# Transposing half of the normalised input by DMA instead of on TensorE, with its loads moved up

## The diff under test

For tiles 8 to 15 of x (groups 2 and 3) the TensorE transposes and the copies out of PSUM are dropped; SyncE issues a transposing transfer for each, from the normalised tile into `xnT`, in units 4, 5, 8 and 9. TensorE waits for those transfers ahead of units 8 and 12. VectorE's `x_norm` of tiles 12 to 15 waits for the transfers of tiles 8 to 11, which read the same four buffers. Tiles 10 to 15 of x are loaded two in each of units 2, 3 and 4, in place of one in each of units 2 to 7.

```diff
--- before.py
+++ after.py
@@ -175,6 +175,7 @@
     d_g4b = [sem("d_g4b%d" % i) for i in range(NRG)]
     d_y = [sem("d_y%d" % i) for i in range(NYB)]
     d_tr = [sem("d_tr%d" % i) for i in range(2)]
+    d_xt = sem("d_xt")
     d_h = [sem("d_h%d" % i) for i in range(NT)]
 
     s_ident, s_zero = sem("s_ident"), sem("s_zero")
@@ -400,10 +401,23 @@
             for f in range(NPH):
                 sp.dma_start(out=g4_rows(m % NRG, f, 0), in_=gt[m % NRG][:, f, 0:GSW]).then_inc(d_g4[m % NRG], 16)
 
+        def xn_tr(n):
+            sp.wait_ge(s_xn, n + 1)
+            c0 = NMETA + (n - 1) * 128
+            sp.dma_start_transpose(out=xnT[:, :, c0:c0 + 128], in_=xn_x[(n - 1) % 4]).then_inc(d_xt, 16)
+
         for m in range(NU):
             copy_g(m)
-            if m < 8:
+            if m < 2:
                 load_x(8 + m)
+            elif m < 5:
+                load_x(6 + 2 * m)
+                load_x(7 + 2 * m)
+            for t in X_AT:
+                if m in (X_AT[t] + 1, X_AT[t] + 2):
+                    n = 4 * t + 1 + 2 * (m - X_AT[t] - 1)
+                    xn_tr(n)
+                    xn_tr(n + 1)
         sp.wait_ge(s_xn, NT + 1)
         sp.dma_start(out=gain_a[:, :], in_=gains_d[2:3, :].partition_broadcast(128)).then_inc(d_ga, 16)
         sp.dma_start(out=gain_b[:, :], in_=gains_d[1:2, :].partition_broadcast(128)).then_inc(d_gb, 16)
@@ -529,8 +543,10 @@
 
         for m in range(NU):
             cc, tg = m % 4, m // 4
-            if cc == 0:
+            if cc == 0 and tg < 2:
                 pe.wait_ge(s_xT, 4 * tg + 5)
+            elif cc == 0:
+                pe.wait_ge(d_xt, 64 * (tg - 1))
             if tg == 0:
                 pe.wait_ge(d_wb[2 * cc], 16)
                 glu_meta(cc, 0, s_bvm)
@@ -539,10 +555,6 @@
                 pe.wait_ge(d_wb[2 * cc + 1], 16)
                 glu_meta(cc, 1, s_bgm)
             glu_g(m)
-            for t in X_AT:
-                if m == X_AT[t] + 2:
-                    x_tr(4 * t + 1)
-                    x_tr(4 * t + 2)
             if m == 2:
                 x_tr(5)
                 x_tr(6)
@@ -551,10 +563,6 @@
                 x_tr(8)
             if m >= AHEAD:
                 conv(m - AHEAD)
-            for t in X_AT:
-                if m == X_AT[t] + 3:
-                    x_tr(4 * t + 3)
-                    x_tr(4 * t + 4)
 
 
         def ch(cc, t):
@@ -922,7 +930,9 @@
                 dve.scalar_tensor_tensor(out=xn_meta, in0=meta_sb, scalar=scol(X_RS + 16, NMETA),
                                          in1=gain_a[0:NMETA, :], op0=ALU.mult, op1=ALU.mult).then_inc(s_xn, 1)
                 return
-            if i >= 4:
+            if i >= 12:
+                dve.wait_ge(d_xt, 64)
+            elif i >= 4:
                 dve.wait_ge(s_xtr, n - 3)
             dve.scalar_tensor_tensor(out=xn_x[i % 4], in0=ystage[:, i % NXS, :], scalar=scol(X_RS + i),
                                      in1=gain_a[:, :], op0=ALU.mult, op1=ALU.mult).then_inc(s_xn, 1)
@@ -1014,13 +1024,8 @@
                     x_norm(4 * t + 1)
                     x_norm(4 * t + 2)
                 if m == X_AT[t] + 2:
-                    x_copy(4 * t + 1)
-                    x_copy(4 * t + 2)
                     x_norm(4 * t + 3)
                     x_norm(4 * t + 4)
-                if m == X_AT[t] + 3:
-                    x_copy(4 * t + 3)
-                    x_copy(4 * t + 4)
             if m >= AHEAD:
                 ln_add(m - AHEAD)
```

## What the kernel has to compute

```python
def mixer(xn, w_in, conv_a_w, conv_b_w, conv_b_bias, ln_b_gain, ln_b_bias, w_out):
    h = jnp.einsum("btd,de->bte", xn, w_in)
    b_gate, c_gate, h_a, glu_val, glu_gate = jnp.split(
        h, [W_A, 2 * W_A, 3 * W_A, 3 * W_A + W_B], axis=-1)
    y_a = b_gate * causal_depthwise_conv(c_gate * h_a, conv_a_w)
    g = glu_val * jax.nn.sigmoid(glu_gate)
    z = causal_depthwise_conv(g, conv_b_w) + conv_b_bias.astype(g.dtype)
    y_b = jax.nn.silu(layer_norm(z, ln_b_gain, ln_b_bias))
    y = jnp.concatenate([y_a, y_b], axis=-1)
    return jnp.einsum("bte,ed->btd", y, w_out)

# 16 meta tokens stand ahead of x; h = [meta, x]
mix = mixer(rms_norm(h, pre_mix_norm[l]), w_in[l], ...)
h = h + rms_norm(mix, post_mix_norm[l])
ff = swiglu(rms_norm(h, pre_ffn_norm[l]), w_gate[l], w_up[l], w_down[l])
h = h + rms_norm(ff, post_ffn_norm[l])
```

## Where the time went without the edit

| | |
|---|---|
| time, median of 3 | 726.3 us (726.13 to 726.56) |
| the profiled execution's own time | 726.61 us |
| its span on the slowest core (core 7) | 725.0 us |
| spans of cores 0 to 7 | 723.4, 724.1, 722.3, 723.3, 721.5, 724.9, 721.7, 725.0 us |
| TensorE matmuls busy | 705.0 us, 97% of the span |
| VectorE, ScalarE, GpSimd busy | 293.7, 245.0, 131.7 us |
| TensorE's share of the chain that ended last | 90% |
| queue of SyncE, ScalarE (hardware): share of 16 DMA engines | 12.8% |
| queue of GpSimd (software) | 40.0% |

### Its profile

One profiled execution on the slowest core, in us unless ns is written; L12 is line 12 of the kernel. 1 busy time (PEld: TensorE's weight loads), 2 busy tenths in 40 slices (PEclk: granted clock), 3 DMA queues, 4 the chain that ended last, 5 costly groups with the idle time before them and its releaser, 6 DMA issues.

```text
span 725.0 us, 11892 instructions; the slowest of 8 cores (721.5 to 725.0 us)
## 1 busy us (share of the span) xinstructions
PE 705.0 (97%) x4033; PEld 337.8 (47%) x4033; DVE 293.7 (41%) x508; ACT 245.0 (34%) x584; POOL 131.7 (18%) x259
## 2 busy tenths in 40 slices
PE   7899899999989999999999999999999999999996
PEld 4455555544434544444444444444444444444442
DVE  3666533788867851121112144432121112213332
ACT  5455446466766641111111232312111111112111
POOL 4256451101003241222211100001111111000000
PEclk9999999999999999999999999999999999999999
DMA  8966452446349999667655552213565555301111
GB/s 201 214 171 149 89 104 78 84 84 110 60 74 197 186 176 179 108 113 129 100 91 84 76 104 87 88 59 74 72 85 73 76 75 74 55 1 59 59 58 59
DMA packets 56081, 72.78 MB, mean 100 GB/s; under 512 B 31045, under 2 KB 31045, under 8 KB 56022
## 3 DMA queue, kind: packets, MB, share of 16 engines
q0 software_dynamic: 23648, 46.81, 40.0%
q1 hardware_dynamic: 32374, 25.21, 12.8%
HBM read 91.13 MB, written 8.39 MB: 137 GB/s over the span
## 4 chain that ended last, share of the span: by engine, by line
PE 90%; DMA 5%; DVE 2%; issue 2%; ACT 1%; SPq 1%; DVEq 0%; POOL 0%; ACTq 0%; POOLq 0%
PE bank L448 59%; PE bank L691 21%; PE bank L647 6%; DMA sb_y<-x 3%; DMA sb_w_out<-w_in 2%; PE bank L525 2%; PE bank L455 1%; ACT sb_g4mem L817 0%; SPq L401 0%; DVE sb_xnT L937 0%; PE bank L590 0%; PE bank L583 0%; DVE sb_zb L927 0%; DVE sb_h L1141 0%; DVE sb_sq L1064 0%
## 5 line engine op out<-in xcount | busy, mean ns | idle before, releaser
L448 PE MATMUL bank<-sb_xn2T,sb_wr 128*128 128x512 bf16 x1408 | 304.2, 379 | 0.0
L448 PEld LDWEIGHTS bank<-sb_xn2T,sb_wr 128*128 128x128 bf16 x1408 | 137.8, 98 | 166.1
L1170 DVE TENSOR_TENSOR sb_actb<-bank,sb_sring 128x512 bf16<-128x512 f32 x88 | 60.9, 692 | 238.1 <-PE bank L448 236.7
L691 PE MATMUL bank<-sb_w_down,sb_actb 128*128 128x512 bf16 x704 | 152.3, 379 | 0.0
L891 ACT ACTIVATE sb_sring<-bank 128x512 f32<-128x512 f32 x88 | 52.5, 597 | 243.2 <-PE bank L448 243.1
L691 PEld LDWEIGHTS bank<-sb_w_down,sb_actb 128*128 128x128 bf16 x704 | 68.9, 98 | 83.1
L448 PE MATMUL bank<-sb_xnT,sb_wr 128*128 128x512 bf16 (+1 forms) x448 | 85.9, 349 | 0.0
L255 POOL DMA_DIRECT2D sb_wr<-w_gate x44 | 23.2, 528 | 274.3 <-PE bank L448 269.5
L448 PE MATMUL bank<-sb_xnT,sb_w_out 128*128 128x512 bf16 x256 | 59.9, 385 | 0.9 <-DVE sb_xnT L937 0.9
L647 PE MATMUL bank<-sb_w_out,sb_y 128*128 128x512 bf16 x256 | 56.9, 379 | 2.5 <-DVE sb_h L1141 2.5
L448 PEld LDWEIGHTS bank<-sb_xnT,sb_wr 128*128 128x128 bf16 x448 | 38.7, 97 | 44.1
(11 more groups left out here) (104 smaller groups left out, 488.3 us busy)
## 6 DMA issues: line engine op xcount, KB each, us to landing
sb_wr<-w_gate POOLq DMA_DIRECT2D x44, 256.0 KB, 3.8
sb_wr<-w_up POOLq DMA_DIRECT2D x44, 256.0 KB, 4.6
sb_y<-x SPq DMA_DIRECT2D x16, 512.0 KB, 7.7
sb_h<-x POOLq DMA_DIRECT2D x16, 512.0 KB, 7.3
out<-sb_h SPq DMA_DIRECT2D x15, 512.0 KB, 2.6
sb_w_down<-w_down POOLq DMA_DIRECT2D x22, 256.0 KB, 6.2
sb_wr<-w_in POOLq DMA_DIRECT2D x12, 256.0 KB, 4.6
sb_g4mem<-sb_gt SPq DMA_DIRECT2D x64, 34.0 KB, 2.6
```

What stands on the lines that cost most here:

```text
L448: mm = pe.matmul(bank[:, 0:ncol], w[:, k, :], src[:, k, col0:col0 + ncol], start=(k == 0), stop=(k == KD - 1))
L691: mm = pe.matmul(banks[bank_d(g) + dh][:, :], actb[:, f, j * 128:(j + 1) * 128], w_down[:, f, dh * 512:(dh + 1) * 512], start=(f == 0), st ...
L1170: dve.tensor_tensor(out=actb[:, f, t2 * 512:(t2 + 1) * 512], in0=bank_u(n)[:, :], in1=sring[n % 2][:, :], op=ALU.mult).then_inc(s_act, 1)
```

## Timing with the edit

Slower: a run takes 1.6% more time than it did.

The changed kernel takes 737.67 us (median of 4 runs, 736.82 to 738.23) against 726.21 us before: the ratio is 1.016, 95% interval 1.0143 to 1.0178. It is slower by 11.5 us, where 8 us less was forecast. Runs that a disturbance of a die lengthened are left out throughout. Beside the time, which is that of the slowest core, the mean of all eight cores' spans is of use: 722.2 us before, 732.9 us after.

A forecast was written before the change was run, and what follows sets the result against it. TensorE was taken to bound the mixer's first half: 2.7 us for three transpose pairs plus 5.8 us of stall gave 8.5 us, so 726.3 - 8.5 + 0.5 = 718.3 us, range 716.3 to 722.0.

The forecast's parts named there:

- TensorE sets the time there: Mixer's first half: TensorE is busy throughout the stretches behind, so all 8.5 us removed from it are on the path.
- a pair of its transposes costs 0.90 us: Mixer units on the slowest core: convs follow in 5.71 us with a pair, 4.81 without; three pairs save 2.7 us.
- the unit stalled by a late tile of x: Mixer unit with the last pair, slowest core: 10.61 us falls to a plain 4.81 us, saving 5.8 us.
- cores which stalled less gain less, but were ahead: Other cores in the mixer: those that stalled less gain less, but were up to 3.5 us ahead; no term given.
- the transfers take 1.2 us to issue and 3.1 us to land: Eight new transfers on SyncE's queue: priced by the eight the kernel already has, 1.2 us issue, 3.1 us landing.
- at least a unit of slack: New transfers: tiles 8 to 11 are normalised by 57.7 us and wanted near 63 us.
- the three units of slack: New transfers of tiles 12 to 15, ahead of unit 12: three units between normalising and need.
- the loads of x hold the first four back a little: SyncE's queue: x loads, moved up, share it and may delay the first four transfers; 0.5 us allowed.
- The named way to the other side: Units 8 and 12: four transposes, behind and slowed by 1 MB of x, make TensorE wait; 730 us, slower 0.05.

## Looking back

### Why the prediction was wrong

**The main cause.** TensorE's transposes were cheap and in time; the transfers that replace them land after TensorE wants them. TensorE stood still 5.9 us ahead of unit 8 and 6.0 us ahead of unit 12 on the slowest core, its granted clock fell to 0.50 behind each wait, and it lost 2.6 and 2.3 us more on the 16 matmuls that followed. With all the transfers in place but no wait for them the kernel took 725.6 us, against 737.7 us: by the ratios the two waits, with the clock, are worth 11.9 us. (It is chance that the two waits of the slowest core add up to 11.9 us too. With the slow matmuls its two units were 16.9 us above plain ones; without the waits, other delays come to light.) The transfers are issued into a stage whose DMA engines were already 63% busy (core 0, 50 to 100 us); there the share rose to 90%. On the slowest core issue took up to 4.3 us, and landing 6.8 us in the median and 9.8 at most.

**That TensorE sets the time there, and that a pair of its transposes costs 0.90 us.** Right as far as shown. A unit (two projections of eight matmuls each and a conv) takes 5.71 us with a pair and 4.81 us without in every trace, wherever no wait intervenes; the four pairs are 3.6 us.

**That the unit stalled by a late tile of x gives back all that it has above a plain one, 8.5 us with the three other pairs.** Mis-sized. Of the 8.5 us, 3.6 us are four pairs and 4.9 us the late tile (10.61 - 5.71). With the earlier loads alone the kernel gained 2.3 us. The stall was read on the slowest core of one execution, where it was near its largest; the mean of the eight cores is 8.62 - 5.71 = 2.9 us. In the trace with the earlier loads alone another core was slowest, for a wait at 34 us that has nothing to do with it. That cores which stalled less gain less, but were ahead, was said and not counted.

**That the transfers take 1.2 us to issue and 3.1 us to land, have at least a unit of slack, and so cost 0.5 us.** This is the step that failed: in place of 0.5 us the waits cost 11.9 us. The 3.1 us was read from the FFN stage, where transfers go one at a time beside little other traffic, and was taken for what one takes anywhere. Of it, about 1.2 us is time in which the transfer fills all 16 engines, and with other traffic its packets are under way for 2.8 us of all 16. Four of them, with 1 MB of x and the re-laying copies (`copy_g`), didn't get through in time. For group 2 the lateness is in the issue: that of tiles 8 and 9 took 5.97 us, and with `copy_g` behind it this moved tiles 10 and 11 from 56.2 us, where they were normalised, to 64.0 us, while TensorE wanted them at 63.0 us. For group 3 the three units of slack weren't there: its last tiles were normalised at 83.9 us and wanted at 90.7 us, less than a unit and a half later, and they took 10.8 us from the start of issue at 85.9 us.

**That the loads of x hold the first four back a little.** Too small, and not the whole of the traffic. How the loads are paired doesn't matter: with x loaded as before, the transfers alone gave 736.9 us. What is in flight does. With the last two tiles of x behind the first four transfers and the `w_in` loads moved to units 12 and 13, the mean unit 8 fell from 12.20 to 8.72 us, the mean unit 12 from 12.47 to 7.06 us. From the start of the last pair's issue until TensorE went on it was 6.9 us there, against 10.6 us in the changed kernel (means of the cores). With four tiles of x moved so, unit 8 fell to 7.15 us, but then x was late and unit 12 took 11.80 us: the last pair was as quick (6.7 us), but TensorE wanted it 2.2 us behind the start of its issue, and not 5.1. So traffic isn't all: the DMA share of core 0 from 50 to 100 us was back at 62% in that kernel, and the transfers must also start early enough. Neither kernel came below the one before; the better was 0.4% above it.

**The named way to the other side** (transfers landing 10 to 12 us after issue, TensorE waiting 6 us ahead of units 8 and 12, lowered clock, 730 us) was what took place, with landings of up to 9.8 us on the slowest core; its chance of 5% and its price were wrong, and so in part was its reason. It put the lateness down to 1 MB of x. Ahead of unit 12 no load of x was under way, only those of `w_in` and the re-laying copies. It took 12 us of loss against 8.5 us of gain. The runs put it so: 11.9 us for the waits, and 5.6 us for other work that the traffic delays (re-laying copies landing in 6.8 us instead of 2.4 us on a core), against only 2.3 + 3.6 = 5.9 us of gain. That these come to 11.6 us, where 11.5 us was measured, proves nothing, as they are differences of the same four times and the 5.6 us is the remainder. But the trace without the waits bears it out: its units are 5.7 us longer in all than plain ones. In the changed kernel itself this doesn't show, since there only units 8 and 12 are longer than 4.81 us, by 15.1 us together in the mean of the cores.

**Left open:** what SyncE's order alone costs, and what in group 3 delays the last pair when no large load is under way (6.9 us from the start of the pair's issue until TensorE goes on, where 1.2 us of issue for the first and 3.1 us to landing for the second would make 4.3 us). Issuing the transfers from ScalarE took SyncE's order away and was slower (744.6 us), but put them one unit later and stopped ScalarE. Smaller transfers, or tiles normalised a unit earlier, weren't tried.

### What to carry to other kernels

A transfer that takes over work from a compute engine has to be priced in the stage where it will run, not as the latency of a lone one: add its engine time to the stage's DMA share, and see what else lands there and when. Then count its slack from the moment its input is ready to the moment its output is wanted, with everything that stands ahead of it in its queue; here that was 6.8 us for a pair that took 10.8 us from the start of its issue. In this kernel an on-chip transpose in a busy TensorE stream, 0.45 us a tile and no wait, was not beaten by a transfer that TensorE must wait for. And a stall on the slowest core of one execution is better priced at its mean over the cores: here 2.9 us, with 2.3 us measured, against 4.9 us.

### What the hardware showed that was not expected

- The cost of a transposing transfer in quiet. Kernel before, FFN stage, one issued at 467.69 us (columns as above; the last three are granted clock, DMA share, GB/s):

```profile
469.00:470.00 1.00, 1.00 (x7) 0.42 (x5) 0.18 (x1) 0.00 (x0) 0.00 (x0) 1.00 1.09 209
470.00:471.00 1.00, 1.00 (x6) 0.47 (x5) 0.00 (x0) 0.00 (x0) 0.00 (x0) 1.00 0.14 28
```

  About 1.2 us of all 16 engines at some 210 GB/s. In the mixer stage, issued from ScalarE, eight of them moved 2.10 MB in 22.5 us of packet time on all 16, 93 GB/s by that measure. The Trainium skill, DMA: Bandwidth & Descriptors, section "Latency and other measured facts", has 261 GB/s for a transpose with a strided middle dimension and 350 to 400 for a contiguous one; neither is reached here, and for this transfer the measurement decides.
- Issue of one such transfer isn't free beside other traffic: 1.2 us in quiet, up to 4.3 us in SyncE's queue and 5.2 us in ScalarE's (core 7), where ScalarE's next activation came 6.5 us after the one before.
- The clock. Behind the wait of 5.9 us the granted clock was 0.50 from 69 to 74 us, the lower level of 1.2 GHz, and 16 matmuls took 6.2 us instead of 3.63. On the slowest core it also was 0.91 from 210 to 230 us, with the output projection at 58.6 us instead of 56.9 us, behind a wait of 2.5 us which the kernel before has as well, at 1.00 on its slowest core. That is 1.7 us of that core's longer span which no change of this code touches; why it fell there wasn't tried.
